# Two modulation chunks computed between the gate tiles instead of in the K stage of a hybrid attention step

## The chip, the cores and the metric

The kernel runs as one program on the 8 cores of a Trainium2 chip, each core on its own block of the tokens, with no exchange between cores. The time is the device time of the slowest core, in microseconds (us). Each core has TensorE (PE, with its weight loads PEld), VectorE (DVE), ScalarE (ACT), GpSimd (POOL) and SyncE (SP), which here only issues transfers (DMA) from the memory in HBM to the core's SBUF.

## The reference

One layer of a diffusion backbone: a modulation from the conditioning vectors, three token mixers on one normalised input, gates, an output projection, then a gated feed-forward layer. What matters here:

```python
m = jax.nn.silu(cond) @ w_mod + b_mod          # cond: 2 vectors of 1024; m: 6 * 1024 each
shift1, scale1, gate1, shift2, scale2, gate2 = split(m, 6)
h = rmsnorm(x, norm1_g) * (1 + scale1) + shift1
q, k, v, p_in, c_in, g_in = split(h @ w_in)
y_a, y_b, y_c = attention(q, k, v) @ w_oa, pool(p_in) @ w_ob, conv(c_in) @ w_oc
gates = sigmoid(g_in + b_gate)                 # 3 * 1024 columns
x = x + gate1 * ((gates[0] * y_a + gates[1] * y_b + gates[2] * y_c) @ w_out)
h2 = rmsnorm(x, norm2_g) * (1 + scale2) + shift2
x = x + gate2 * ((silu(a) * b) @ w_down),  a, b = split(h2 @ w_gu)
```

`w_mod` is 1024 x 6144, so the modulation is 12 chunks of 512 columns. Chunks 8 and 9 hold `scale2`, which is first needed after the output projection.

## The kernel before

**Units.** All weights are streamed in units of 128 x 1024 floats (512 KB), one transfer each. A unit is one output tile of a projection (`v`, `k`, `q`, `gate`, ...) or a quarter of a modulation chunk (`mod`, q, r with r = 0 to 3). `UNITS` is the order of the transfers, `MADE` the order in which PE uses them; SP issues the loads strictly in the order of `UNITS` (L385). Raw weights stand in a ring of 6 slots. Before SP issues a load it waits until the unit 6 places ahead in the list has left its slot:

```python
before = RAW_BEFORE[u]
if before is not None:
    sp.wait_ge(*(low_at(before) if is_split(before) else done(before)))
```

Projection units are **split**: ACT rounds the raw weights to a high part (`upper`, L811), DVE subtracts it to get the low part (`lower`, L1067), and after `lower` the raw slot is free. `upper` and `lower` work three split units ahead of PE, in a ring of four. Modulation units are **plain**: PE reads the raw slot itself (`mod_unit`, L460), so the slot is free only when PE is done with the unit.

**A modulation chunk.** Four units of four small matmuls (128 x 32 weights, 256 columns, in the four column groups of the array) gather in one PSUM bank. ACT copies the bank to `mod_rows` (`copy_mod`, L827), PE transposes it back into the bank (`mod_turn`, L468), DVE adds the parts up (`mod_sum`, L1079, L1084), which frees the bank. `norm_gain` (L1091) makes `1 + scale2` times the norm's weights of chunks 8 and 9.

**Stages in order.** Input norm; V stage (`v` units 0 to 3) and K stage (`k` units 0 to 3), each a product of 48 matmuls with 352 columns (L491), with chunks 5 to 9 behind v0, v1, v2, v3 and k0 and each chunk's `mod_turn` one unit later; the V products are turned behind their units (`v_turn`, L537, L539). Then Q units, six mixer units (L568, L569), the **gate stage**, `mix`, `out`, feed-forward.

**The gate stage.** 24 gate units, here g0 to g23 (g N is `("gate", N // 3, N % 3)`), 16 matmuls each (L553, L554), in 10 steps s of `STEP_GATES = (3, 2, 2, 2, 2, 2, 2, 2, 3, 4)` gates. Attention head s is worked beside them: at the start of step s PE makes `scores(s)` (L583, L584), which must wait for `exponential(s - 1)` of ACT (L888, L889); `turn(s - 1)` (L604) stands behind the second gate of a step. At gate g the three engines run, in this order:

- ACT: `upper` of g + 3, copies of attention data, and at the first gate of a step `exponential(s)`, which waits for DVE's `maximum(s)`
- DVE: `lower` of g + 3, at the first gate of a step `maximum(s)` (L1163, L1164, L1166), at some gates small attention work, `gate_sum(g)` (L1124), two taps of the convolution (L1214)
- PE: gate g, then the attention work; gate g needs `gate_sum(g - 2)`, which frees its bank

Chunks 10 and 11 come behind the output projection, from six slots of their own and the ring.

Of the kernel before, what the change touches and what calls it, by code (L numbers as in the profile page):

```python
# [26 lines left out]
KD = D // P  # L27
# [3 lines left out]
PAIRS = NAW // P  # L31
# [64 lines left out]

K_CHUNKS = CHUNKS - 2
UNITS = chunk(0) + chunk(1) + KV[:TOGETHER] + chunk(2) + chunk(3)
# [10 lines left out]
UNITS += [("pool", 0, 0), ("pool", 1, 0), ("glu_gate", 0, 0), ("glu", 0, 0), ("glu_gate", 1, 0), ("glu", 1, 0)]  # L109
UNITS += [("gate", m, b) for m in range(KD) for b in range(3)]  # L110
MADE += UNITS[len(MADE):]
# [14 lines left out]
U_Q = AT["q", 0, 0]  # L126
U_GATE = AT["gate", 0, 0]
U_MIX = AT["mix", 0, 0]
U_OUT = AT["out", 0, 0]
# [26 lines left out]
STEP_GATES = (3, 2, 2, 2, 2, 2, 2, 2, 3, 4)  # L156
STEP_AT = [U_GATE + sum(STEP_GATES[:s]) for s in range(len(STEP_GATES) + 1)]

# [25 lines left out]
def build(nc, arrays):  # L184
# [4 lines left out]
    with ExitStack() as ctx:  # L189
# [165 lines left out]
        def done(u):  # L355

            return unit_done, MADE_AT[UNITS[u]] + 1
# [9 lines left out]
        def bank_of(kind, n):  # L367
            return {"kv": 2 * (n % 3), "mod": 6 + n % 2 if n < K_CHUNKS else 2 - n % 2, "own": 4 + n % 2, "out": 3 + n % 2, "down": 2 + n % 2}[kind]

        MIXER_BANK = {("pool", 0): 6, ("pool", 1): 7, ("glu_gate", 0): 0, ("glu", 0): 1, ("glu_gate", 1): 2, ("glu", 1): 3}  # L370

        with nc.Block() as block:
# [58 lines left out]
            def _(pe):  # L431
# [12 lines left out]
                def mod_unit(q, r):  # L444
                    u = AT["mod", q, r]
                    pe.wait_ge(*raw_at(u))
                    if r == 0 and q >= 2:

                        pe.wait_ge(mod_read, q - 1)
                    if r == 0 and q >= K_CHUNKS:  # L450

                        pe.wait_ge(mix_read, KD - 1)
                    if u == 0:
                        pe.wait_ge(stack_ready, 1)

                    for x in range(2):
                        for half in range(2):
                            at = GROUP * (2 * x + half)
                            w = slice(512 * x + 256 * half, 512 * x + 256 * (half + 1))
                            m = mm(ps[at:at + GROUP, bank_of("mod", q), 0:2 * P], stack[:, 2 * r + x, :], raw_of(u)[:, w],  # L460
                                   start=(r == 0), stop=(r == 3), tile_position=(0, at))
                    m.then_inc(unit_done, 1)
# [32 lines left out]

                def kv_product(n):
                    pe.wait_ge(*low_at(kv_unit(n)))
                    if n < PAIRS + 3:
                        pe.wait_ge(v_out, n - 2)
                    else:  # L500
                        pe.wait_ge(k_ready, n - PAIRS - 2)
                    kv_steps(n, range(KD))

# [229 lines left out]
                for n in range(2 * PAIRS):  # L733
                    if n < TOGETHER:
                        kv_steps(n, range(HALF_K, KD))
                    else:
                        kv_product(n)
                    if EARLY + n < K_CHUNKS:
                        for r in range(4):
                            mod_unit(EARLY + n, r)  # L740
                    if EARLY + n - 1 < K_CHUNKS:
                        mod_turn(EARLY + n - 1)
                    if n < PAIRS:
                        v_turn(n)
# [5 lines left out]
                for s in range(len(STEP_GATES)):  # L750
                    if 0 < s < HEADS:
                        scores(s)
                    for n in range(STEP_GATES[s]):
                        own_unit(STEP_AT[s] + n, STEP_AT[s] + n - U_GATE + PAIRS)
                        if n == 0 and s == 0:
# [47 lines left out]
            def _(act):  # L803
# [188 lines left out]
                for s in range(len(STEP_GATES)):  # L992
                    for n in range(STEP_GATES[s]):
                        upper(STEP_AT[s] + n + AHEAD)
                        if n == 0 and s >= 2:
# [66 lines left out]
            def _(dve):  # L1062
# [134 lines left out]

                def gate_sum(u):
                    n = u - U_GATE
                    dve.wait_ge(*done(u))  # L1200
                    halves_sum(gates[:, n, :], bank_of("own", n + PAIRS)).then_inc(own_free, 1)
# [121 lines left out]
                for n in range(2 * PAIRS):  # L1323
# [4 lines left out]
                    if EARLY + n - 1 < K_CHUNKS:  # L1328
                        mod_sum(EARLY + n - 1)
                    if n == 7:  # L1330
                        norm_gain(1, SCALE2, "norm2_g", 9, range(KD))
                    if n < PAIRS:
# [22 lines left out]
                for s in range(len(STEP_GATES)):  # L1355
                    for n in range(STEP_GATES[s]):
                        lower(STEP_AT[s] + n + AHEAD)
                        if n == 0 and 0 < s < HEADS:
# [3 lines left out]
                        if n == 1 and s == 1:  # L1362
                            ctx_normalise()
                        gate_sum(STEP_AT[s] + n)
                        for j in range(TAPS_PER_UNIT * (STEP_AT[s] + n - U_GATE), min(TAPS_PER_UNIT * (STEP_AT[s] + n - U_GATE + 1), CONV_K)):
                            conv_tap(j)
# [270 lines left out]
```

## Time and profile before

| | |
|---|---|
| median of 3 runs | 432.74 us (432.69 to 433.34) |
| the profiled execution | 428.89 us |
| its slowest core (core 0), first to last instruction | 427.1 us |
| the other cores | 423.1 to 425.5 us |
| PE / DVE / ACT / POOL busy on core 0 | 385.3 / 295.3 / 215.0 / 128.5 us |
| mean granted TensorE clock of core 0 | 0.977 |

Times of the trace are counted from the core's first instruction. All rows are of core 0 where no other core is named. The chain of work that ended last is 71% PE, 13% DVE, 8% DMA and 5% ACT. PE's busy time counts pipelined matmuls whose ends are modelled, so a full PE is not at its peak, but an idle PE is idle.

### The profile page before, as it was taken

How to read it: one execution, taken by the hardware profiler on the slowest of the kernel's cores; microseconds unless marked ns; L12 is line 12 of the kernel's file. 1: busy time of each engine (PE TensorE's matmuls, PEld its weight loads, DVE VectorE, ACT ScalarE, POOL GpSimd, SP SyncE). 2: the span in 40 equal slices, each digit the busy share in tenths (PEclk: the TensorE clock that was granted, in tenths of full speed). 3: DMA queues.
4: the chain of work that ended last, by engine and by line, in shares of the span. 5: the costliest groups of instructions: out<-in, count | busy, mean ns of one | idle time of the engine just before them, and what ended most of it. 6: DMA issues, size and time to landing. Idle time of an engine off the chain costs nothing.

```text
span 427.1 us, 7767 instructions; the slowest of 8 cores (423.1 to 427.1 us)
## 1 busy us (share of the span) xinstructions
PE 385.3 (90%) x3020; PEld 360.2 (84%) x3020; DVE 295.3 (69%) x534; ACT 215.0 (50%) x387; POOL 128.5 (30%) x164
## 2 busy tenths in 40 slices
PE   0556999899999999889799989989999999999992
PEld 0225778788999999889699979879999999999992
DVE  0488643222279569989885789878988988877753
ACT  4417152222177455555378356486756666665530
POOL 0000031000020049999500005525464535422210
PEclk9985999999999999999999998999999999999998
DMA  7999899989558539555296999267888888768002
GB/s 182 329 292 328 249 330 300 320 312 266 196 169 230 214 108 306 172 185 164 87 315 235 307 323 332 92 246 252 266 265 299 250 271 255 253 209 296 0 2 61
DMA packets 32132, 98.97 MB, mean 232 GB/s; under 512 B 4576, under 2 KB 8800, under 8 KB 32096
## 3 DMA queue, kind: packets, MB, share of 16 engines
q1 hardware_dynamic: 30944, 96.64, 69.8%
q10 hardware_dynamic: 1152, 1.84, 1.4%
q8 instruction: 24, 0.39, 0.4%
q14 instruction: 12, 0.10, 0.1%
HBM read 97.68 MB, written 0.79 MB: 231 GB/s over the span
## 4 chain that ended last, share of the span: by engine, by line
PE 71%; DVE 13%; DMA 8%; ACT 5%; issue 2%; SPq 0%; DVEq 0%; ACTq 0%
PE ps L441 25%; PE ps L491 13%; PE ps L442 10%; DMA w_raw<-weights_dram 5%; PE ps L553 4%; DVE w_lo L1067 4%; PE ps L460 3%; PE ps L568 3%; PE ps L670 3%; DMA x<-xT_dram 2%; PE ps L554 2%; PE ps L477 2%; PE ps L569 2%; ACT w_hi L811 2%; PE ps L686 1%
## 5 line engine op out<-in xcount | busy, mean ns | idle before, releaser
L1067 DVE TENSOR_TENSOR w_lo<-w_raw,w_hi 128x1024 fp32r<-128x1024 f32 x88 | 109.3, 1248 | 27.6 <-ACT w_hi L811 26.9
L811 ACT ACTIVATE w_hi<-w_raw 128x1024 fp32r<-128x1024 f32 x88 | 91.4, 1055 | 34.5 <-PE ps L442 20.4
L441 PE MATMUL ps<-h_hi_lo,w_hi 128*128 128x320 f32 x352 | 91.2, 346 | 1.1 <-DVE h_hi_lo L1399 0.9
L442 PE MATMUL ps<-h_hi_lo,w_lo 128*128 128x160 f32 x352 | 83.0, 236 | 0.0
L441 PEld LDWEIGHTS ps<-h_hi_lo,w_hi 128*128 128x128 f32 x352 | 66.0, 187 | 2.0 <-issue 1.4
L442 PEld LDWEIGHTS ps<-h_hi_lo,w_lo 128*128 128x128 f32 x352 | 67.1, 191 | 0.0
L553 PE MATMUL ps<-x_mixers_hi_lo,w_hi 128*128 128x320 f32 x224 | 59.9, 348 | 0.2 <-DVE gates L1124 0.2
L491 PE MATMUL ps<-x_hi_lo,w_hi 128*128 128x352 f32 x256 | 54.2, 335 | 3.1 <-DVE x_hi_lo L1096 3.1
L554 PE MATMUL ps<-x_mixers_hi_lo,w_lo 128*128 128x160 f32 x224 | 53.0, 237 | 0.0
L491 PEld LDWEIGHTS ps<-x_hi_lo,w_hi 128*128 128x128 f32 x256 | 43.7, 195 | 5.5 <-issue 5.5
L441 PE MATMUL ps<-hidden_hi_lo,w_hi 128*128 128x320 f32 x176 | 46.2, 348 | 0.0
L554 PEld LDWEIGHTS ps<-x_mixers_hi_lo,w_lo 128*128 128x128 f32 x224 | 42.8, 191 | 0.0
L553 PEld LDWEIGHTS ps<-x_mixers_hi_lo,w_hi 128*128 128x128 f32 x224 | 42.1, 188 | 0.6 <-issue 0.3
L442 PE MATMUL ps<-hidden_hi_lo,w_lo 128*128 128x160 f32 x176 | 41.5, 236 | 0.0
L1067 DVE TENSOR_TENSOR w_lo<-w_raw_late,w_hi 128x1024 fp32r<-128x1024 f32 x28 | 34.8, 1242 | 8.5 <-ACT w_hi L811 8.4
L811 ACT ACTIVATE w_hi<-w_raw_late 128x1024 fp32r<-128x1024 f32 x28 | 29.2, 1055 | 12.0 <-PE ps L442 12.0
L442 PEld LDWEIGHTS ps<-hidden_hi_lo,w_lo 128*128 128x128 f32 x176 | 33.6, 191 | 0.0
L441 PEld LDWEIGHTS ps<-hidden_hi_lo,w_hi 128*128 128x128 f32 x176 | 33.0, 188 | 0.0
L1519 POOL TENSOR_TENSOR up_rows<-up_rows 128x160 f32<-128x160 f32 x22 | 17.9, 813 | 49.3 <-DVE up_rows L1124 49.3
L491 PE MATMUL ps<-x_hi_lo,w_lo 128*128 128x352 f32 x128 | 31.5, 328 | 0.0
L1509 POOL TENSOR_SCALAR x_normed<-x_own,gain 128x128 f32<-128x128 f32 (+1 forms) x16 | 11.8, 750 | 55.7 <-DVE x_own L1274 55.7
L460 PE MATMUL ps<-w_raw,silu_c_stack 128*32 128x256 f32 x328 | 22.7, 396 | 6.0 <-DMA w_raw<-weights_dram 5.9
(191 smaller groups left out, 679.5 us busy)
## 6 DMA issues: line engine op xcount, KB each, us to landing
w_raw<-weights_dram SPq DMA_DIRECT2D x133, 512.0 KB, 6.1
w_raw_late<-weights_dram SPq DMA_DIRECT2D x33, 512.0 KB, 5.0
x<-xT_dram SPq DMA_DIRECT2D x4, 832.0 KB, 10.7
w_raw_kept<-weights_dram SPq DMA_DIRECT2D x6, 512.0 KB, 9.7
bias<-rpb_dram ACTq DMA_DIRECT2D x8, 224.0 KB, 3.3
x_own<-xT_dram SPq DMA_DIRECT2D x1, 640.0 KB, 5.4
yT_dram<-x_normed SPq DMA_DIRECT2D x4, 160.0 KB, 2.2
past_k<-past_kT_dram SPq DMA_DIRECT2D x1, 512.0 KB, 10.0
```

What stands on the lines that cost most here:

```text
L441: mm(out[:, 0:2 * NO], wh, rows[:, 0:2 * NO], start=first, stop=False)
L442: return mm(out[:, 0:NO], wl, rows[:, 0:NO], start=False, stop=last)
L460: m = mm(ps[at:at + GROUP, bank_of("mod", q), 0:2 * P], stack[:, 2 * r + x, :], raw_of(u)[:, w], start=(r == 0), stop=(r == 3), tile_posit ...
L491: m = mm(ps[:, bank + c, 0:HALF_T], w, X[:, a, k, EX + c * HALF_T:EX + (c + 1) * HALF_T], start=(k == 0 and part_ == 0), stop=(k == KD - 1 ...
L553: mm(out.rearrange("p (a n) -> p a n", a=2), wh, xm[:, k, :, 0:NO], start=(k == 0), stop=False)
L554: m = mm(out[:, 0:NO], wl, xm[:, k, 0, 0:NO], start=False, stop=(k == KD - 1))
L568: mm(out[:, 0:MT], wh, xm[:, k, a, :], start=(k == 0 and a == 0), stop=False)
L670: m = mm(ps[:, bank + b, 0:NO], raw_of(u)[:, tile(k)], rows[:, i, :], start=(i == 0), stop=(i == n - 1))
L811: nc.scalar.activation(hi[:, slot(u), :], raw_of(u), ACT.Copy).then_inc(hi_ready, 1)
L1067: nc.vector.tensor_tensor(lo[:, slot(u), :], raw_of(u), hi[:, slot(u), :].bitcast(F32), ALU.subtract).then_inc(lo_ready, 1)
L1509: m = nc.gpsimd.tensor_scalar(xn2[:, k, a:b], x1[:, k, a:b], gain[:, 1, k, j:j + 1], 0.0, ALU.mult, ALU.add)
L1519: nc.gpsimd.tensor_tensor(rows[:, 3, :], rows[:, 0, :], rows[:, 1, :], ALU.mult).then_inc(up_step, 1)
```

## The change

Chunks 8 and 9 leave the K stage (`K_CHUNKS` 10 to 8). Their eight units stand one by one behind gates 5, 6, 7, 8 (chunk 8, here m0 to m3) and 10, 11, 12, 13 (chunk 9, n0 to n3), both chunks in PSUM bank 2. `copy_mod`, `mod_turn` and `mod_sum` move to the gates named in the tables. n0 waits until `mod_sum(8)` has read the bank. `v_turn(3)`, which stood behind chunk 8 on PE, now stands between the halves of k0. `norm_gain` of `norm2_g` moves behind `mod_sum(9)`.

```diff
-K_CHUNKS = CHUNKS - 2
+K_CHUNKS, GATE_CHUNKS = 8, (8, 9)
+UNIT_BEHIND = dict(zip([("mod", q, r) for q in GATE_CHUNKS for r in range(4)], (5, 6, 7, 8, 10, 11, 12, 13)))
+COPY_AT = {9: 8, 14: 9}
+TURN_BEHIND = {9: 8, 14: 9}
+SUM_AT = {10: 8, 15: 9}
...
-UNITS += [("gate", m, b) for m in range(KD) for b in range(3)]
+for _g in range(3 * KD):
+    UNITS += [("gate", _g // 3, _g % 3)] + [unit for unit, g in UNIT_BEHIND.items() if g == _g]
...
@@ mod_unit (PE)
-                        pe.wait_ge(mod_read, q - 1)
-                    if r == 0 and q >= K_CHUNKS:
+                        pe.wait_ge(mod_read, q if q == GATE_CHUNKS[1] else q - 1)
+                    if r == 0 and q == GATE_CHUNKS[0]:
+
+                        pe.wait_ge(ctx_exp, 1)
+                    if r == 0 and q >= CHUNKS - 2:
...
@@ V and K stage (PE)
+                    elif n == PAIRS:
+                        kv_product(n, range(HALF_K))
+                        v_turn(PAIRS - 1)
+                        kv_steps(n, range(HALF_K, KD))
                     else:
-                        kv_product(n)
+                        kv_product(n, range(KD))
...
@@ gate stage (PE)
-                        own_unit(STEP_AT[s] + n, STEP_AT[s] + n - U_GATE + PAIRS)
+                        g = STEP_AT[s] + n
+                        own_unit(GATE_AT[g], g + PAIRS)
+                        for unit, behind in UNIT_BEHIND.items():
+                            if behind == g:
+                                mod_unit(unit[1], unit[2])
+                        if g in TURN_BEHIND:
+                            mod_turn(TURN_BEHIND[g])
...
@@ gate stage (ACT)
-                        upper(STEP_AT[s] + n + AHEAD)
+                        g = STEP_AT[s] + n
+                        if g in COPY_AT:
+                            copy_mod(COPY_AT[g])
+                        if g + AHEAD < 3 * KD:
+                            upper(GATE_AT[g + AHEAD])
...
@@ gate stage (DVE)
-                        lower(STEP_AT[s] + n + AHEAD)
+                        g = STEP_AT[s] + n
+                        if g in SUM_AT:
+                            mod_sum(SUM_AT[g])
+                            if SUM_AT[g] == 9:
+                                norm_gain(1, SCALE2, "norm2_g", 9, range(KD))
+                        if g + AHEAD < 3 * KD:
+                            lower(GATE_AT[g + AHEAD])
```

How the instructions then stand (line numbers of the changed kernel are some lines higher: L392 there is L385 here, L470 is L460, L478 is L468, L614 is L604, L593 is L583).

SP before, in the gate stage: the loads of g1 to g6, the load of `x_own`, g7 to g12, two stores, g13 to g23. Every load waits for a `lower`.

```order
L385 DMA w_raw<-weights_dram 128x1024 [waits w_lo_ready] x6
L418 DMA x_own<-xT_dram 128x8x160 [waits unit_done]
L385 DMA w_raw<-weights_dram 128x1024 [waits w_lo_ready] x6
L421 DMA new_kT_dram<-new_k 128x4x32 [waits k_hi_ready]
L423 DMA new_vT_dram<-new_v 128x4x32 [waits v_copied]
L385 DMA w_raw<-weights_dram 128x1024 [waits w_lo_ready] x11
```

SP in the changed kernel, from behind `x_own` on: g6, m1, g7, m2, g8; m3; the two stores; g9; g10; n0; g11; n1; g12; n2 and g13; n3; g14. Five of these, and three loads behind them, wait for `unit_done`, which is PE's own progress.

```order
L392 DMA w_raw<-weights_dram 128x1024 [waits w_lo_ready] x5
L392 DMA w_raw<-weights_dram 128x1024 [waits unit_done]
L428 DMA new_kT_dram<-new_k 128x4x32 [waits k_hi_ready]
L430 DMA new_vT_dram<-new_v 128x4x32 [waits v_copied]
L392 DMA w_raw<-weights_dram 128x1024 [waits w_lo_ready]
L392 DMA w_raw<-weights_dram 128x1024 [waits unit_done]
...
L392 DMA w_raw<-weights_dram 128x1024 [waits w_lo_ready] x2
L392 DMA w_raw<-weights_dram 128x1024 [waits unit_done]
L392 DMA w_raw<-weights_dram 128x1024 [waits w_lo_ready]
```

The load of g9 moved behind m3 (which waits until PE is done with m0) and the stores; the load of g14, the last row, moved behind n3 (which waits until PE is done with n0).

PE before, from the last matmuls of g14 to `scores(7)`:

```order
L553 MATMUL ps<-x_mixers_hi_lo,w_hi 128x320
L554 MATMUL ps<-x_mixers_hi_lo,w_lo 128x160
L604 MATMUL ps<-ident,prob 128x128 x6
L583 MATMUL ps<-k_hi,q_hi 128x448
L584 MATMUL ps<-k_hi,q_hi 128x256
```

PE in the changed kernel, from n3 over g14 (15 of its 16 rows left out) to `scores(7)`:

```order
L470 MATMUL ps<-w_raw,silu_c_stack 32x256 x4
L563 MATMUL ps<-x_mixers_hi_lo,w_hi 128x320
...
L478 MATMUL ps<-ident,mod_rows 128x128 x2
L614 MATMUL ps<-ident,prob 128x128 x6
L593 MATMUL ps<-k_hi,q_hi 128x448
```

`mod_turn(9)` now stands ahead of `turn(5)` and `scores(7)`; on ACT its `copy_mod(9)` stands behind `exponential(6)`.

DVE in the changed kernel, at g9 and g10: `lower` of g12, `maximum(4)` (three rows of it), the sum of g9 and its taps, then `mod_sum(8)`, then `lower` of g13.

```order
L1092 TENSOR_TENSOR w_lo<-w_raw,w_hi 128x1024
L1188 ISA prob,softmax_stats<-ps,bias 128x448
...
L1149 TENSOR_REDUCE gates<-ps 128x160
L1238 SCALAR_TENSOR_TENSOR conv<-conv_in,cols,conv 128x160
L1238 SCALAR_TENSOR_TENSOR conv_tap<-conv_in,cols,conv_tap 128x160
L1104 TENSOR_REDUCE mod<-ps 128x4 x2
L1109 TENSOR_TENSOR mod<-mod,cols 128x8
L1092 TENSOR_TENSOR w_lo<-w_raw,w_hi 128x1024
```

The rows L1104 and L1109 are new there; without them the taps of g9 were followed by `lower` of g13 at once.

## Rows read from the trace of the kernel before

**Rows 1.** Busy time by stage: us, each engine (instructions), PE clock, DMA share, GB/s.

```profile
79.00:125.00 46.00, 45.45 (x333) 42.73 (x334) 16.06 (x36) 12.65 (x26) 2.70 (x2) 1.00 0.74 241
154.30:234.60 80.30, 75.04 (x643) 72.89 (x642) 67.88 (x143) 47.76 (x102) 50.93 (x72) 1.00 0.64 207
```

**Rows 2.** The chain that ended last, V and K stage: start us, us, what.

```profile
88.97 1.86 PE ps L460 x32
90.83 0.37 PE ps L468 x2
...
91.86 7.75 PE ps L491 x48
99.61 1.86 PE ps L460 x32
101.47 0.37 PE ps L468 x2
101.84 7.76 PE ps L491 x48
109.82 15.21 PE ps L491 x96
```

**Rows 3.** What PE waited for in the gate stage: us in total, times, longest.

```profile
PE ps L583 <- ACT prob L889: 5.1, 3, 2.8
```

**Rows 4.** Timeline of the gate stage, PE, ACT and DVE: start us, us, what, [idle before].

```profile
171.66 0.60 PE L610 MATMUL ps<-ident,ctx_prob 128*128 128x128 f32 x4
...
175.98 1.04 ACT L811 ACTIVATE w_hi<-w_raw 128x1024 fp32r<-128x1024 f32 x1
...
177.05 1.22 DVE L1067 TENSOR_TENSOR w_lo<-w_raw,w_hi 128x1024 fp32r<-128x1024 f32 x1 [0.77 <-ACT w_hi L811]
...
190.56 0.52 DVE L1214 SCALAR_TENSOR_TENSOR conv_tap<-conv_in,cols,conv_tap 128x160 f32<-128x160 f32 x1
191.90 1.22 DVE L1067 TENSOR_TENSOR w_lo<-w_raw,w_hi 128x1024 fp32r<-128x1024 f32 x1 [0.82 <-ACT w_hi L811]
...
194.84 1.21 DVE L1067 TENSOR_TENSOR w_lo<-w_raw,w_hi 128x1024 fp32r<-128x1024 f32 x1
```

**Rows 5.** Weight loads, one alone and four in a row: issue ns, start; issue to landing.

```profile
L385 SPq DMA_DIRECT2D w_raw<-weights_dram x1: 352/352/352, 173.8 to 173.8; - x1
DMA to landing us min/median/max: 3.2/3.2/3.2
...
L385 SPq DMA_DIRECT2D w_raw<-weights_dram x4: 328/393/439, 89.6 to 90.9; - x4
DMA to landing us min/median/max: 4.9/6.4/8.0
```

**Rows 6.** SP's two stores in the gate stage: start us, us of issue.

```profile
166.41 0.64 SPq L421 DMA_DIRECT2D new_kT_dram<-new_k  x1
167.09 0.51 SPq L423 DMA_DIRECT2D new_vT_dram<-new_v  x1
```

**Rows 7.** A chunk's copy (all 12 grouped, mean ns) and its sum (K stage).

```profile
L827 ACT ACTIVATE mod_rows<-ps 128x256 f32<-128x256 f32 x12 | 4.6, 381 | 27.1 <-PE ps L460 18.0 <-PE ps L468 9.1
...
101.88 0.24 DVE L1079 TENSOR_REDUCE mod<-ps 128x4 f32<-128x8 f32 x2 [0.21 <-PE ps L468]
```

**Rows 8.** Timeline around `scores(7)`, PE and ACT.

```profile
203.86 0.82 PE L604 MATMUL ps<-ident,prob 128*128 128x128 f32 x6
...
207.23 0.19 ACT L889 ACTIVATION_READ_ACCUMULATOR prob<-ps,softmax_stats 128x1 f32 x1
...
207.47 0.47 PE L583 MATMUL ps<-k_hi,q_hi 128*128 128x448 f32 x1 [2.79 <-ACT prob L889]
```

**Rows 9.** Core 3, busy time and clock around its `scores(7)`, columns as in rows 1.

```profile
203.00:206.00 3.00, 0.36 (x4) 0.12 (x2) 2.97 (x8) 1.22 (x5) 2.78 (x4) 1.00 0.43 135
206.00:209.00 3.00, 2.96 (x15) 2.92 (x16) 2.31 (x6) 2.64 (x4) 2.81 (x3) 0.72 0.10 40
209.00:212.00 3.00, 3.00 (x18) 3.00 (x18) 3.00 (x8) 0.28 (x1) 0.00 (x0) 0.71 0.53 153
```

More of the change, by code:

```diff
@@ L127 @@
 U_GATE = AT["gate", 0, 0]
+GATE_AT = [AT["gate", g // 3, g % 3] for g in range(3 * KD)]
 U_MIX = AT["mix", 0, 0]
@@ L156 @@
 STEP_GATES = (3, 2, 2, 2, 2, 2, 2, 2, 3, 4)
-STEP_AT = [U_GATE + sum(STEP_GATES[:s]) for s in range(len(STEP_GATES) + 1)]
+STEP_AT = [sum(STEP_GATES[:s]) for s in range(len(STEP_GATES) + 1)]
 PLAIN = {u for u, unit in enumerate(UNITS) if unit[0] in ("mod", "mix")}
@@ L367, in bank_of @@
         def bank_of(kind, n):
-            return {"kv": 2 * (n % 3), "mod": 6 + n % 2 if n < K_CHUNKS else 2 - n % 2, "own": 4 + n % 2, "out": 3 + n % 2, "down": 2 + n % 2}[kind]
+            return {"kv": 2 * (n % 3), "mod": 6 + n % 2 if n < K_CHUNKS else 2 if n in GATE_CHUNKS else 2 - n % 2, "own": 4 + n % 2, "out": 3 + n % 2, "down": 2 + n % 2}[kind]
         MIXER_BANK = {("pool", 0): 6, ("pool", 1): 7, ("glu_gate", 0): 0, ("glu", 0): 1, ("glu_gate", 1): 2, ("glu", 1): 3}
@@ L494, in kv_steps, with kv_product @@
                         m.then_inc(unit_done, 1)
-                def kv_product(n):
+                def kv_product(n, ks):
                     pe.wait_ge(*low_at(kv_unit(n)))
@@ L501, in kv_product @@
                         pe.wait_ge(k_ready, n - PAIRS - 2)
-                    kv_steps(n, range(KD))
+                    kv_steps(n, ks)
                 def kv_together():
@@ L648, in pool_products @@
                     pe.wait_ge(mix_in, 16 * 9)
+                    pe.wait_ge(mod_read, CHUNKS - 2)
                     for t in range(2):
@@ L742, in _ @@
                         mod_turn(EARLY + n - 1)
-                    if n < PAIRS:
+                    if n < PAIRS - 1:
                         v_turn(n)
@@ L1196, in attended, with gate_sum @@
                     nc.vector.tensor_copy(ya[:, i, OL:NO], ps[:, 7, 2 * P:2 * P + OC]).then_inc(o_ready, 1)
-                def gate_sum(u):
-                    n = u - U_GATE
-                    dve.wait_ge(*done(u))
+                def gate_sum(n):
+                    dve.wait_ge(*done(GATE_AT[n]))
                     halves_sum(gates[:, n, :], bank_of("own", n + PAIRS)).then_inc(own_free, 1)
@@ L1329, in _ @@
                         mod_sum(EARLY + n - 1)
-                    if n == 7:
-                        norm_gain(1, SCALE2, "norm2_g", 9, range(KD))
                     if n < PAIRS:
@@ L1363, in _ @@
                             ctx_normalise()
-                        gate_sum(STEP_AT[s] + n)
-                        for j in range(TAPS_PER_UNIT * (STEP_AT[s] + n - U_GATE), min(TAPS_PER_UNIT * (STEP_AT[s] + n - U_GATE + 1), CONV_K)):
+                        gate_sum(g)
+                        for j in range(TAPS_PER_UNIT * g, min(TAPS_PER_UNIT * (g + 1), CONV_K)):
                             conv_tap(j)
```

## The prediction

> **What bounds the kernel now.** I read the busy time by stage first. In the V and K stage PE is full (45.45 of 46 us) and DVE is a third busy; in the gate stage PE still works 75.0 of 80.3 us, with DVE at 67.9, and the DMA engines at 0.64 of their time [rows 1]. So the K stage is PE's, and the gate stage is nearly PE's, with 5.3 us of idle time in it. Next the chain of waits. Chunk 8 stands on it for 1.86 us behind v3, chunk 9 for 1.86 us behind k0, and the turns of chunks behind them for 0.37 us each; no piece of the chain in this stretch is a transfer [rows 2]. Then the waits of PE in the gate stage: 5.1 of the 5.3 us idle are three waits, each of `scores(s)` for the exponential of the head before [rows 3]. Last the timeline of ACT and DVE there, which says why the exponential is late. DVE runs from the `lower` of one gate to the next with one gap a step, of 0.8 us, ahead of the second `lower`: it waits for ACT's `upper`, which itself stands behind the exponential [rows 4]. So the gate stage turns on a ring of work, `maximum`, exponential, `upper`, `lower`, sum, taps, `lower`, `maximum`, and what delays a weight in it delays the step. The reader should see that PE has room in this stage and that ring has none.
>
> **What the K stage gives back.** The two chunks are 2 x 1.86 us. With them go the turn behind k0, 0.37 us, and the one behind k1, which is what lies between the end of k1 at 101.84 + 7.76 = 109.60 and k2 at 109.82: 0.22 us [rows 2]. That is 4.3 us. `v_turn(3)` stays as long as it was. Its new place has to leave DVE time for V's copies and for `lower` of k1 before k0 ends: the second half of k0 is 3.9 us of PE [rows 2], one `lower` is 1.2 us [rows 4], so the move is hidden as long as the copies stay under 2.7 us. The loads of k0 and later ones come earlier in the list by four or eight places, so no weight is missing. Everything behind moves up by 4.3 us. The clock times below are those of the profile before, with this shift left out.
>
> **What the units cost PE.** A unit is a quarter of 1.86 us, 0.47 us; eight are 3.7 us and two turns 0.74. m0 and m1 fall into the wait ahead of `scores(3)`, n0 into that ahead of `scores(5)`, n3 into that ahead of `scores(7)`; the rest makes PE late by a part of its lead over DVE. I take nothing for them; the bound above is 4.5 us (a rival below).
>
> **What they cost the ring of raw slots.** This is the term I trust most for the direction. Before, every load in this stage waited for a `lower`, nine gates ahead of use. Now a load six places behind a plain unit waits until PE is done with that unit, and the loads behind it queue on SP.
>
> *g9.* The load of m3 waits for PE to finish m0, which follows g5: 171.66 + 0.47 = 172.13 [rows 4]. SP issues m3 (0.35 us), then the two stores, which take 0.64 and 0.51 us and small gaps [rows 5, 6], so g9 is issued about 173.8. Alone in the queue a load landed after 3.2 us; in a row of four the landings went from 89.6 + 4.9 to 90.9 + 8.0, 1.5 us apart [rows 5]. Both ways g9 lands at 177.0. ACT took it up at 175.98 [rows 4]. The least is +1.0 us, and with the first landing of the row of four, 4.9 us, it is +2.7. I take 1.3: nothing but m3 and one bias load is in flight, so the lone load is nearer. DVE's gap before `lower` of g9 shows that it waits for just this [rows 4].
>
> *g14.* n0 needs the bank that `mod_sum(8)` reads. DVE gets there when the taps of g9 end, at 190.56 + 0.52 = 191.08 [rows 4]; two reductions take 0.24 [rows 7], n0 0.47, so SP is released at 191.8. It issues n3, then g14. g14 lands 3.2 + 1.5 us later, 196.5; `upper` takes 1.04, so `lower` of g14 starts at 197.6 and not at 194.84 [rows 4, 5]: +2.8 us at least, +4.5 with the slower landing. I take 3.2 for the semaphores and a bias load on the way. The other gates come through: g11 and g15 are issued 3 us and more before an `upper` that is itself late by now, g12 has the ACT wait for `maximum(4)` to lie in, and g10 and g13 have no unit of PE to wait for that ends late.
>
> One page has another price for these landings. The Trainium skill (DMA: Bandwidth & Descriptors, Anatomy of one DMA) fits a transfer by a fixed 2.0 us and its bytes at 436 GB/s, measured on GpSimd's queue. For 512 KB an estimate from it is 3.2 us alone, as the row has it, and 1.2 us, not 1.5, for one queued behind; by that the sum would be 0.3 us lower. The rows decide, since they are from this queue.
>
> **What chunk 9 costs at `scores(7)`.** `exponential(6)` ended at 207.42 and `scores(7)` began at 207.47 [rows 8]. Now `copy_mod(9)` (0.38 us [rows 7]) stands behind that exponential, and `mod_turn(9)` (0.37 us [rows 2]) and `turn(5)` (0.82 us to its last end [rows 8], some 0.6 of issue) stand ahead of `scores(7)`. `turn(5)` lay in the wait before. That is 0.38 + 0.37 + 0.6 = 1.3 us, at most 1.6; nothing if PE were later than ACT for another reason. From there to the end of the stage PE waits for nothing but 0.2 us, so the delay stays. `copy_mod(8)` and `mod_sum(8)` lie in gaps (ACT's wait for `maximum(4)`, DVE's 0.82 us ahead of `lower` of g13 [rows 4]); `mod_sum(9)` and the gain delay DVE by less than PE is late by then. The cover gone, each would add about 0.5 us.
>
> **The sum.** -4.3 + 1.3 + 3.2 + 1.3 = +1.5 us. The profiled execution took 428.89 us for a span of 427.1, so this is 430.4 for one like it; its median stands 3.85 us higher, and I add the difference to the median: 432.74 + 1.5 = 434.2 us. With all terms at their ends it is +0.6 to +4.5.
>
> **Rivals.**
>
> *The weights are in time (faster).* The place is the load of g14: if it lands within 194.84 - 1.04 - 191.8 = 2.0 us of SP's release, and g9 at once, the stage loses only the 1.3 us at `scores(7)`, and the time is 432.74 - 3.0 = 429.7. If only g9 is late it is 431.0. Every load in rows 5 took 3.2 us or more, which speaks against; for it speaks that ACT and DVE have gaps of 0.8 us a step, and that POOL's work, which slows some of DVE's, isn't shifted with the delay.
>
> *PE becomes the bound.* PE is busy 75.0 of 80.3 us [rows 1]; if its 4.5 us all add and the ring hides behind them, the K stage's gain comes back whole: 432.74 - 4.3 + 4.5 = 432.9. Against it: the units stand where PE waited [rows 3].
>
> *The clock falls (slower still).* On core 0 the wait of 2.79 us ahead of `scores(7)` left the clock at full [rows 8], but core 3 idled longer (0.36 us busy of 3) and then was granted 0.72 and 0.71 over the next two stretches of 3 us, so a part of them at 1.2 GHz and not at 2.4 [rows 9]. In the changed kernel PE waits there for the copy, and waits at n0 too. The two stretches lose 0.28 x 3 + 0.29 x 3 = 1.7 us of PE's work; I take 1.5, since a little of it may lie in waits. From there the stage is PE's: 432.74 + 1.5 + 1.5 = 435.7. The Trainium skill (TensorE: Matmul & The Clock Gate, Part 1) has an array that idles fall back to the half rate; core 3 agrees, core 0 doesn't.
>
> **How the numbers follow.** The sum as worked out: 0.40, at +0.6 to +2.4 us. The clock as well: 0.20. The weights in time: 0.25, of it 0.17 for both and 0.08 for g14 alone. PE as the bound: 0.15. A difference under 0.2% (0.87 us) can't be told from none here. Faster takes the third case, 0.25; the same takes the fourth and the low end of the first, 0.20; slower the rest, 0.55. The range runs from 431.2, which leaves out the case where both weights are in time, to 436.8, the clock's case with the slower landings. The likeliest case alone is 433.3 to 435.1.
>
> **What would show it.** In the profile after: k2 starts 4.3 us earlier against v3's end; ACT's `upper` of g9 and of g14 wait for a DMA of `w_raw`, 1 us and 3 us; PE waits for `mod` (DVE) at n0 by about 1 us; `scores(7)` starts 1.3 us behind its exponential, with PE waiting for `mod_rows` ahead of it; the gate stage is about 86 us long on core 0. I am wrong if no `upper` there waits for a transfer, or if the stage grows by less than 4.3 us.

## The result, and the profile after

The changed kernel took **441.15 us** (median of 4 runs, 440.79 to 442.61) where the kernel before took 432.72: a ratio of 1.0183, 95% interval 1.0139 to 1.0226. That is +8.4 us where +1.5 was forecast and +4.1 was the upper end of the range. Three later comparisons gave 1.0117, 1.0174 and 1.0158, so the change costs some 5 to 8 us. Executions in which one die ran at a lower granted clock throughout, and took over 1.5% longer, are left out of every time and ratio. The profiled execution took 441.14 us; its slowest core is core 1 with 439.3 us, and core 0 has 431.3.

The chain that ended last shows the K stage of core 0 as forecast: k0's two halves with `v_turn(3)` between them, and k1 to k3 behind in one piece, with no chunk and no `mod_turn`, which answers to [rows 2]. Columns: start us, us, what.

```profile
78.29 0.64 PE ps L470 x8
78.93 0.37 PE ps L478 x2
79.30 0.44 PE ps L547 x4
79.95 7.76 PE ps L501 x48
87.93 3.81 PE ps L501 x24
91.73 0.44 PE ps L547 x4
92.39 27.16 PE ps L501 x168
```

From the first matmul of v0 to the last of k3 core 0 takes 83.5 us instead of 87.6. The gate stage gives it back twice. Its windows on core 0, columns as in [rows 1] (the V and K stretch, then the gate stage from the last mixer matmul to the last gate matmul):

```profile
73.56:119.56 46.00, 44.98 (x305) 43.48 (x304) 16.38 (x30) 13.05 (x28) 2.71 (x2) 1.00 0.59 177
150.59:239.00 88.41, 81.86 (x710) 76.08 (x709) 67.25 (x150) 48.61 (x104) 48.47 (x72) 0.98 0.76 237
```

88.4 us instead of 80.2, and PE idles 6.5 us of it. Core 1 takes 92.9. What was waited for there, on core 1 (total us, times, longest):

```profile
DVE w_lo L1092 <- ACT w_hi L832: 20.9, 10, 6.6
ACT w_hi L832 <- DMA w_raw<-weights_dram: 20.4, 5, 8.1
...
PE ps L630 <- DVE inverse_sums_wide L1214: 4.8, 1, 4.8
...
PE ps L470 <- DVE mod L1104: 2.8, 1, 2.8
```

On core 0 of the kernel before ACT waited for no transfer in this stage, and PE's waits were the 5.1 us of [rows 3]. Now weights are late, ACT stands for them, DVE for ACT, PE for DVE. Which ones are late is in ACT's timeline (core 0; the four `upper` are those of g9, g10, g12 and g14; the last field is the idle time before the row, and its releaser):

```profile
176.47 1.06 ACT L832 ACTIVATE w_hi<-w_raw 128x1024 fp32r<-128x1024 f32 x1 [4.26 <-DMA w_raw<-weights_dram]
...
179.65 1.06 ACT L832 ACTIVATE w_hi<-w_raw 128x1024 fp32r<-128x1024 f32 x1 [1.64 <-DMA w_raw<-weights_dram]
...
187.47 1.06 ACT L832 ACTIVATE w_hi<-w_raw 128x1024 fp32r<-128x1024 f32 x1 [1.97 <-DMA w_raw<-weights_dram]
...
199.59 1.06 ACT L832 ACTIVATE w_hi<-w_raw 128x1024 fp32r<-128x1024 f32 x1 [6.53 <-DMA w_raw<-weights_dram]
```

The prediction had g9 and g14 and said that g10 and g12 come through. SP and the DMA engines around g9 (core 0: SP's timeline; then the load of g9, issue in ns and landing in us; then bytes moved in 40 slices of 0.3 us from 166 to 178 us):

```profile
168.58 0.33 SPq L392 DMA_DIRECT2D w_raw<-weights_dram  x1
168.96 0.43 SPq L428 DMA_DIRECT2D new_kT_dram<-new_k  x1
169.43 0.51 SPq L430 DMA_DIRECT2D new_vT_dram<-new_v  x1
169.98 8.97 SPq L392 DMA_DIRECT2D w_raw<-weights_dram  x5
```

```profile
L392 SPq DMA_DIRECT2D w_raw<-weights_dram x1: 672/672/672, 170.0 to 170.0; - x1
...
DMA to landing us min/median/max: 6.5/6.5/6.5
```

```profile
GB/s 0 0 0 0 0 0 0 0 0 0 0 96 55 246 382 328 259 322 249 190 161 7 96 287 273 396 376 336 411 405 408 394 402 381 451 341 382 273 232 109
DMA packets 1771, 2.47 MB, mean 206 GB/s; under 512 B 1131, under 2 KB 1259, under 8 KB 1769
```

For 3.3 us nothing moves: SP stands behind m3, which waits until PE is done with m0. Then m3, two stores and g9 go out together. g9 is issued 1.4 us behind m3 and lands after 6.5 us (8.0 on core 1), where a lone load took 3.2 [rows 5].

The last thing to see is TensorE's clock. Core 1, PE's two long waits (behind g7 for the inverse sums, which stand on DVE behind `lower` of g9; and at n0 for `mod_sum(8)`), and the windows of 3 us around them:

```profile
182.37 0.47 PE L630 MATMUL ps<-ident,inverse_sums_wide 128*128 128x128 f32 x1 [4.77 <-DVE inverse_sums_wide L1214]
...
198.20 1.08 PE L470 MATMUL ps<-w_raw,silu_c_stack 128*32 128x256 f32 x8 [2.78 <-DVE mod L1104]
```

```profile
177.00:180.00 3.00, 0.59 (x9) 0.11 (x8) 0.00 (x0) 0.55 (x1) 2.75 (x7) 1.00 0.95 313
180.00:183.00 3.00, 0.62 (x2) 0.35 (x3) 2.39 (x7) 1.73 (x3) 2.83 (x5) 0.57 1.00 385
183.00:186.00 3.00, 3.00 (x13) 3.00 (x14) 2.97 (x8) 1.25 (x5) 2.83 (x5) 0.50 0.27 111
195.00:198.00 3.00, 0.42 (x4) 0.22 (x2) 2.97 (x7) 2.16 (x5) 2.86 (x4) 0.92 0.34 76
198.00:201.00 3.00, 2.80 (x16) 1.97 (x17) 2.90 (x9) 0.00 (x0) 2.78 (x4) 0.50 0.02 5
201.00:204.00 3.00, 3.00 (x13) 2.91 (x12) 0.55 (x2) 0.00 (x0) 2.11 (x3) 0.50 0.84 235
```

Behind each wait PE is granted 0.50 to 0.57, the lower level of 1.2 GHz or nearly so, over stretches of 6 us, and makes 13 to 16 matmuls in 3 us where it is busy.

**Where the stage loses it.** The end of `gate_sum(g)` on DVE, counted from the last mixer matmul, is a clock of the stage that every kernel has. Each number is the median over eight cores of one profiled execution, worked out from those rows:

```
gate_sum of                   g5    g6    g9    g10   g11   g12   g15   g23
before                       20.8  24.7  35.3  39.3  42.7  46.2  59.0  80.6
before, second profile       20.8  24.7  35.6  39.6  43.3  46.7  59.6  82.0
changed, first profile       20.8  29.5  42.3  47.5  54.3  57.7  69.2  90.9
changed, second profile      20.8  29.3  42.2  47.2  54.4  57.9  69.4  91.0
changed, third profile       21.2  29.8  42.9  47.8  55.8  59.4  70.9  92.8
changed, fourth profile      20.8  29.4  42.6  47.6  55.3  58.7  70.2  91.9
no loads (e2)                20.8  24.8  35.3  39.4  42.7  46.2  60.5  81.5
loads three later (e3)       20.8  24.8  35.3  39.3  42.6  46.1  59.4  81.1
stores later (e4)            20.8  26.5  39.2  43.2  51.2  54.7  66.4  87.9
chunk 8 later (e7)           20.8  24.8  36.8  47.3  51.6  55.0  66.5  88.9
chunk 9 later (e8)           20.8  29.0  40.3  43.9  49.2  52.9  64.5  86.4
loads one later (e9)         20.8  24.8  35.6  39.6  43.0  47.0  60.5  81.9
chunk 9 a gate on (e10)      20.8  29.0  40.8  44.4  49.7  54.7  65.7  87.3
waits filled (e14)           20.8  29.5  41.4  47.0  52.9  56.4  67.9  89.5
```

Against the first profile of before, the four profiles of the changed kernel lose 4.6 to 5.1 us at g6 (`lower` of g9 stands ahead of that sum), 2.2 to 2.6 more by g9 (`lower` of g12), 0.8 to 1.2 at g10, 3.5 to 4.7 at g11 (`lower` of g14), and gain 1.1 to 1.3 back behind. Up to g5 all are alike within 0.4 us.

### The profile page after: what moved, and what is told of

Read it like the earlier page. It is cut to its first block, busy times and chain, and to the rows that moved or that the text cites. A ratio compares the mean times of both kernels' runs of the same rounds, so it can differ in the third digit from the quotient of the medians.

```text
span 439.3 us, 7767 instructions; the slowest of 8 cores (428.4 to 439.3 us)
## 1 busy us (share of the span) xinstructions
PE 394.3 (90%) x3020; PEld 367.9 (84%) x3020; DVE 293.2 (67%) x534; ACT 215.0 (49%) x387; POOL 125.0 (28%) x164
## 4 chain that ended last, share of the span: by engine, by line
PE 75%; DMA 12%; DVE 6%; ACT 4%; issue 2%; SPq 1%; DVEq 0%; ACTq 0%
PE ps L448 24%; PE ps L501 13%; PE ps L449 10%; DMA w_raw<-weights_dram 10%; PE ps L563 7%; PE ps L578 3%; PE ps L681 3%; PE ps L470 3%; PE ps L564 3%; DMA x<-xT_dram 2%; PE ps L579 2%; PE ps L487 2%; PE ps L697 1%; DVE w_lo L1092 1%; ACT w_hi L832 1%
## 5 line engine op out<-in xcount | busy, mean ns | idle before, releaser
L832 ACT ACTIVATE w_hi<-w_raw 128x1024 fp32r<-128x1024 f32 x88 | 91.6, 1055 | 57.7 <-DMA w_raw<-weights_dram 22.4
L563 PE MATMUL ps<-x_mixers_hi_lo,w_hi 128*128 128x320 f32 x224 | 62.9, 360 | 0.0
L564 PE MATMUL ps<-x_mixers_hi_lo,w_lo 128*128 128x160 f32 x224 | 54.2, 242 | 0.0
L563 PEld LDWEIGHTS ps<-x_mixers_hi_lo,w_hi 128*128 128x128 f32 x224 | 44.0, 196 | 0.9 <-issue 0.7
L564 PEld LDWEIGHTS ps<-x_mixers_hi_lo,w_lo 128*128 128x128 f32 x224 | 44.6, 199 | 0.0
L470 PE MATMUL ps<-w_raw,silu_c_stack 128*32 128x256 f32 x328 | 24.1, 400 | 10.6 <-DMA w_raw<-weights_dram 7.8
L1547 POOL TENSOR_TENSOR up_rows<-up_rows 128x160 f32<-128x160 f32 x22 | 17.9, 812 | 49.3 <-DVE up_rows L1149 49.3
```

The source lines that it names most:

```text
L563: mm(out.rearrange("p (a n) -> p a n", a=2), wh, xm[:, k, :, 0:NO], start=(k == 0), stop=False)
L564: m = mm(out[:, 0:NO], wl, xm[:, k, 0, 0:NO], start=False, stop=(k == KD - 1))
L832: nc.scalar.activation(hi[:, slot(u), :], raw_of(u), ACT.Copy).then_inc(hi_ready, 1)
L1547: nc.gpsimd.tensor_tensor(rows[:, 3, :], rows[:, 0, :], rows[:, 1, :], ALU.mult).then_inc(up_step, 1)
```

## The experiments

All ratios are to the kernel before on the same chip, with 95% intervals.

**The kernel before, again** (e1), no edit.

> The kernel before, once more, for a second profile of it. Its first profiled execution was 428.9 us and showed full clock from 42 to 245 us on every core, while the median of its other executions is 432.7 us; the changed kernel's profile showed two stretches of some 14 us at a granted clock of 0.81 (from 134 us and from 246 us). Theory 'clock' (the change brings these stretches about): this profile has none of them, and 428.9 us was chance. Theory 'clock is not the change's' (they come in any execution, and the first profile was one without): this profile shows one or two such stretches, is 432 to 433 us long, and the 3.85 us between the two executions of before are their price.

0.9994 (0.9972 to 1.0017). The profiled execution took 432.3 us; mixer units take 29.4 and mix units 17.4 us on all cores, as in the first profile, with no stretch at 0.81. So two profiles of before lack these stretches, and their absence does not explain the 428.9 us of the first: the ten executions here lie between 429.6 and 432.8. Full clock on every core, as the text above has it for the first profile, is not so: core 3 was at 0.72 and 0.71 from 206 to 212 us [rows 9].

**No loads** (e2). Chunks 8 and 9 are not loaded:

```diff
-    UNITS += [("gate", _g // 3, _g % 3)] + [unit for unit, g in UNIT_BEHIND.items() if g == _g]
+    UNITS += [("gate", _g // 3, _g % 3)]
...
+                        g = UNIT_BEHIND["mod", q, r] + 1
+                        pe.wait_ge(*low_at(GATE_AT[g]))
+                        rows = hi[:, slot(GATE_AT[g]), :].bitcast(F32)
...
```

> The changed kernel without the eight transfers of chunks 8 and 9: their matmuls stand at the same places and read the high part of the next gate's weights, so scale2 comes out of other numbers than it should. All of PE's, ACT's and DVE's work stays, and the ring of raw slots is that of the kernel before. Theory 'ring' (the loss is the loads that queue on SP behind units which PE frees late) and theory 'bandwidth' (the loss is 4.2 MB more to move in this stage, two cores at a time): 428 to 431 us, the forecast without its terms for g9 and g14 (432.7 - 4.3 + 1.3 = 429.7), gate stage near 81 us. Theory 'PE' (the extra matmuls, turns and lower clock are the loss): 437 to 441 us.

**0.9890** (0.9854 to 0.9925), 427.0 us; gate stage 79.5 to 80.8 us. `scale2` and what depends on it come out wrong, as they must. 'PE' is out: all matmuls, turns and copies are there, and the stage is as long as before. The loss is the loads. By the ratio this kernel gains 4.7 us on the kernel before, about the K stage's 4.3, where the text above expected 3.0: the 1.3 us for `scores(7)` are not there.

**Loads three gates later** (e3, and again as e12).

```diff
+LATER = 3
...
-    UNITS += [("gate", _g // 3, _g % 3)] + [unit for unit, g in UNIT_BEHIND.items() if g == _g]
+    UNITS += [("gate", _g // 3, _g % 3)] + [unit for unit, g in UNIT_BEHIND.items() if g + LATER == _g]
...
```

> The changed kernel with each chunk unit's load three gates later in SP's list (m0 behind g8 instead of behind g5, and so on), PE's order as it is: the unit lands about when PE comes to it, and its slot is free when the load six places on is due anyway. As many bytes as in the changed kernel. Theory 'ring': nearly all of the loss in the gate stage is gone, 430 to 433 us, and no `upper` waits over 1 us for a transfer from g9 to g15. Theory 'bandwidth': as slow as the changed kernel within 2 us, 439 to 443 us. Theory 'PE': 437 to 443 us.

**0.9922** (0.9895 to 0.9948), 427.8 us beside 431.0 for the kernel before; 'ring' had 430 to 433. As many bytes as the changed kernel, the stage at 0.86 of the DMA engines instead of 0.76, and yet 10 us faster: 'bandwidth' is out. It is the order. Core 0 of the second run of it (e12), the gate stage's window, then DVE's waits for ACT and PE's longest wait there:

```profile
148.40:228.93 80.53, 79.67 (x710) 74.47 (x709) 68.09 (x150) 48.62 (x104) 50.74 (x72) 1.00 0.86 259
```

```profile
DVE w_lo L1095 <- ACT w_hi L835: 7.3, 9, 1.3
...
PE ps L473 <- DVE mod L1107: 0.9, 1, 0.9
```

PE is busy 79.7 of 80.5 us: the units lie in the 5.3 us that it idled before [rows 1], to the last of them. ACT no longer waits for a transfer. Core 0 of the changed kernel made the same 710 matmuls in 88.4 us: of the 7.9 us more, 5.7 are idle time and 2.2 are busy time, at a granted 0.98.

**Stores later** (e4).

```diff
-                    if u == U_GATE + 12:
+                    if u == GATE_AT[23]:
```

> The changed kernel with the two stores of new_k and new_v, which stand on SP right ahead of the load of g9, moved behind the load of g23. Nothing else is moved. Theory 'stores' (g9 lands 8.0 us after its issue on core 1 because 128 KB in packets under 512 B go ahead of it on the same queue, at 33 to 76 GB/s): g9 lands 2 to 4 us earlier, 437 to 439 us. Theory 'ring' alone: the stores cost SP's 1.2 us only, and most of it comes back at g14: 440 to 441 us.

1.0089 (1.0065 to 1.0114), 435.7 us. `gate_sum(6)` is 2.9 us earlier (26.5 for 29.4), and on core 0 `upper` of g9 waits less than half as long:

```profile
176.24 1.06 ACT L832 ACTIVATE w_hi<-w_raw 128x1024 fp32r<-128x1024 f32 x1 [1.82 <-DMA w_raw<-weights_dram]
```

```profile
L392 SPq DMA_DIRECT2D w_raw<-weights_dram x2: 328/380/432, 170.8 to 171.2; - x2
...
DMA to landing us min/median/max: 3.7/4.4/5.0
```

m3 lands after 3.7 us and g9 after 5.0 instead of 6.5, issued 0.4 us behind m3 instead of 1.4: the two stores cost g9 2.5 us, 1.0 in SP's issue and 1.5 in the queue. They are 128 KB in over 1,000 packets under 512 B (1131 in the stretch above, 75 in one as long here). Here 128 KB of them cost the load behind 1.5 us, as much as a load of 512 KB does [rows 5]. The Trainium skill (DMA: Bandwidth & Descriptors, Why small descriptors are slow) gives each packet a fixed cost on the way through a DMA engine; the row agrees in direction, and no run here separates that cost from others.

**The changed kernel, again** (e5), **and both edits** (e6: loads three later and stores later).

> The changed kernel once more, on the chip of the runs it stands beside, as their measure and for a second profile. The first comparison gave a ratio of 1.0183 to the kernel before; the same ratio is 438.9 us where the kernel before takes 431.0. Its first profile had two stretches of 14 us at a granted clock of 0.81, in the mixer units (31.0 instead of 29.4 us on cores 0 to 3) and in the mix units (19 to 20 instead of 17.4 us). If the change brings them, they are here again; if they are chance, mixer and mix units take 29.4 and 17.4 us here and the ratio is nearer 1.010 to 1.013.

> The loads three gates later (as in the run of that kind before, 0.9922 of the kernel before) and the two stores behind the load of g23 as well. Theory 'ring': the stores cost only because a late g9 stood behind them; with the loads in time SP is ahead of need and they cost nothing, so 0.990 to 0.994. Theory 'stores' (they hold up the queue whatever stands there): up to 2 us more are saved, 0.986 to 0.989.

e5: 1.0117 (1.0074 to 1.0161), mixer and mix units 29.4 and 17.4 us, no stretch at 0.81. e6: 0.9871 (0.9833 to 0.9910). Its middle lies where 'stores' put it, but its interval overlaps those of e3 and e12, and the gate stage is no shorter: 80.4 us by the median of the cores, beside 80.0 and 80.5. So the stores cost nothing that can be measured once the loads are in time.

**One chunk's loads later** (e7: chunk 8's; e8: chunk 9's).

```diff
+LATER = {8: 3, 9: 0}
...
-    UNITS += [("gate", _g // 3, _g % 3)] + [unit for unit, g in UNIT_BEHIND.items() if g == _g]
+    UNITS += [("gate", _g // 3, _g % 3)] + [unit for unit, g in UNIT_BEHIND.items() if g + LATER[unit[1]] == _g]
...
```

> The changed kernel with only m0 to m3 (chunk 8) loaded three gates later; n0 to n3 stay where the change put them. The two stores come to stand behind the load of g10, so they don't stand ahead of g9 either. Prices by the prediction: g9's 1.3 us come back, g14's 3.2 stay. By the waits of the changed kernel's profile (g9 late by 5.8, g10 1.3, g12 3.6, g14 8.1 us on core 1, which partly come one out of the other): if the two chunks' losses add, about half of the 11 us between the changed kernel and the one with all loads later is gone, 432 to 434.5 us where before is 431; if g14's loss is only the first one passed on, nearly all is gone, 428 to 430 us.

> The changed kernel with only n0 to n3 (chunk 9) loaded three gates later; m0 to m3 and the stores stay where the change put them. If the losses add: g9 to g12 stay late by 5 to 6 us, the rest is gone, 433 to 435 us where before is 431. If g14's loss is only the first one passed on: as slow as the changed kernel within 1.5 us, 437 to 439 us. By the prediction's prices (g9 1.3, g14 3.2): below 431 us.

e7: 1.0100 (1.0064 to 1.0136); e8: 1.0048 (1.0016 to 1.0079). Each chunk alone costs a good part of it: gate_sum(23) is 6.9 us (e7, chunk 9 still early) and 4.4 (e8, chunk 8 still early) behind the second profile of before, both together 9 to 11. The two nearly add up, but e7's is no pure price of g14: with chunk 8 shifted it is g13 whose load waits for n0, and the step of g10 loses 6.5 us. The prediction's prices are refuted by e8, which was to be below 431.

**One gate later** (e9): `LATER = 1`.

> The changed kernel with each chunk unit's load one gate later in SP's list (m0 behind g6, and so on), instead of three. Theory 'distance': in the changed kernel a load that waits for PE at a unit is wanted by ACT one gate (some 3.4 us) later, and release, issue and landing take 3.6 to 6 us; two gates are 6.9 us, so one place is enough and nearly all the loss is gone: 0.990 to 0.996 of the kernel before. If the slots must be free before PE gets to the unit at all, about half of the loss stays: 1.000 to 1.006.

**0.9920** (0.9895 to 0.9945), 428.4 us. 'Distance' holds: one place in SP's list is the difference between 1.0158 (the mean of the four ratios of the changed kernel) and 0.9920.

**Chunk 9 a gate on** (e10).

```diff
-UNIT_BEHIND = dict(zip([("mod", q, r) for q in GATE_CHUNKS for r in range(4)], (5, 6, 7, 8, 10, 11, 12, 13)))
-COPY_AT = {9: 8, 14: 9}
-TURN_BEHIND = {9: 8, 14: 9}
-SUM_AT = {10: 8, 15: 9}
+UNIT_BEHIND = dict(zip([("mod", q, r) for q in GATE_CHUNKS for r in range(4)], (5, 6, 7, 8, 11, 12, 13, 14)))
+COPY_AT = {9: 8, 15: 9}
+TURN_BEHIND = {9: 8, 15: 9}
+SUM_AT = {10: 8, 16: 9}
```

> The changed kernel with chunk 9's units behind g11 to g14 instead of g10 to g13 (its copy, turn and sum one gate later too, loads where its units are). n0 then comes after `mod_sum(8)` has read the bank, so PE doesn't wait for it. Theory 'bank' (g14 is late because n0 waits for the sum, by 2.8 to 4.3 us in the profiles): gate_sum(11) comes some 3 us earlier and the ratio falls from 1.0117 to about 1.004 to 1.007. Theory 'distance': g15 now stands one gate behind the end of n0 as g14 did, and is as late: 1.009 to 1.013.

1.0065 (1.0030 to 1.0099). The ratio is where 'bank' put it, but the table says that the reason is another: n0 no longer waits, yet from g10 to g12 the stage loses 3.5 us to before, about as much as the changed kernel (3.4 to 4.8). What is won is won earlier, 1.5 us at g9 and as much again at g10, against the first profile of the changed kernel: the load of g12 now stands behind one that waits for m2 and no longer waits for m3, a gate later. 'Distance' is right for the loads behind n0, and n0's wait for the bank is a small part.

**All three** (e11: loads three later, stores later, chunk 9 a gate on).

> A version to beat both: loads three gates later, the stores behind the load of g23, chunk 9's units one gate on so that n0 doesn't wait for the bank. PE's waits in the gate stage were 1.0 us with the loads three gates later, 0.8 of it at n0. Theory 'PE is the bound there now': 0.985 to 0.990, the gate stage 79.5 to 80.5 us. If ACT and DVE's ring is still the bound: as the run it stands beside, with the loads later alone.

> The loads three gates later and nothing else, again, to stand beside the version with all three edits on one chip: 0.987 to 0.994 of the kernel before. If it is within 0.3% of that version, the stores and n0's wait cost nothing once the loads are in time.

e11 0.9894 (0.9861 to 0.9926), e12 0.9900 (0.9860 to 0.9940). No difference: PE is the bound of the stage in both. The loads later alone are the version that beats both kernels, by some 1% to before.

**The changed kernel a third and fourth time** (e13, e15).

> The changed kernel a third time. The first comparison gave 1.0183 at mean granted clocks of 0.959 to 0.963, the second 1.0117 at 0.971 to 0.974. If the stretches at a granted clock of 0.81 in the mixer and mix units come with the change, they come in some executions here and the ratio lies between the two; if they were of that occasion, all executions are at 0.970 to 0.976, mixer and mix units take 29.4 and 17.4 us in the profile, and the ratio is 1.010 to 1.014.

> The changed kernel a fourth time, to stand beside the run with filled waits on one chip: 1.012 to 1.018 of the kernel before, the gate stage 87 to 94 us by core, the longer ones at a granted clock under 0.97.

e13: 1.0174 (1.0129 to 1.0219); e15: 1.0158 (1.0113 to 1.0204). No stretch at 0.81 in mixer and mix units, and yet as slow as the first time: the stretches of the first profile are not the answer, against my expectation. The gate stage is: over the four profiles it takes 86.6 to 88.5 us on the 11 cores whose granted clock in it is 0.98 or more, and 89.0 to 93.8 on the 21 others.

**Waits filled** (e14). Matmuls that nobody reads stand in PE's two long waits:

```diff
+                def fill(bank, at, count):
+                    for _ in range(count):
+                        mm(ps[:, bank, at:at + P], ident[:, :], ident[:, :], start=(bank == 7), stop=(bank == 7), skip_group_check=True)
...
+                        if g == 10:
+                            pe.wait_ge(o_ready, 1)
+                            fill(7, 0, 10)
...
+                        if g == 7:
+                            fill(2, 3 * P, 18)
```

> The changed kernel with work that nobody uses put into PE's two long waits: 18 matmuls of 128 x 128 behind m2 (ahead of `turn_sums`, where PE idled 4.8 us for the lower part of g9) and 10 ahead of n0 (where it idled 2.8 us for `mod_sum(8)`), some 3.6 and 2.1 us by 0.2 us each. Behind both waits the profiles of the changed kernel show a granted clock of 0.50 to 0.7 over 3 to 6 us on about five of eight cores, and the gate stage is 4 us longer on those (92.0 us by median) than on the others (88.1). Theory 'clock' (the fall of the clock is on the path of the slow cores): the clock stays at 1.00 there, no core's gate stage is over 89.5 us, and the ratio to the kernel before is 1.005 to 1.010. Theory 'transfers only' (the slow cores are slow because their transfers land later, and the clock falls beside that): the gate stage still reaches 92 us and the ratio is 1.012 to 1.018, as without the extra work.

1.0133 (1.0087 to 1.0179), beside e15's 1.0158. The 18 matmuls took 4.3 us and the 10 2.4. Core 1, two of the windows shown above for the changed kernel:

```profile
183.00:186.00 3.00, 2.94 (x27) 2.44 (x29) 2.97 (x8) 0.39 (x2) 2.83 (x4) 1.00 0.48 169
...
198.00:201.00 3.00, 3.00 (x28) 2.47 (x27) 2.32 (x4) 0.00 (x0) 2.78 (x4) 1.00 0.87 328
```

The clock stays at 1.00 on seven cores through the stage, and the stage's median falls from 90.8 us in e15 (89.8 to 91.6 in the four profiles) to 88.4, gate_sum(11) by 2.4 us. So the clock's fall is on the path of the stage. Six cores are under 89.5 us as expected, two are not: core 2 has 90.4 at full clock, and core 7 has 93.0 (granted 0.98). Core 7, the slowest of this execution, is the one on which ACT waited longest for transfers in the stage (17.9 us in total, 12.2 to 16.2 on the others), and its V and K stage had taken 87.9 us already, where the medians of the four profiles are 83.5 to 84.4. That may be why the time moved so little: the interval of the ratio overlaps e15's, so that the whole kernel gains from the filling is not shown. Both theories hold for a part.

## Why the prediction was wrong

The direction, the K stage's 4.3 us and the place of the loss were right; the size of the loss was not, +5.8 us forecast for the gate stage and 9 to 12 found (medians of the cores: 79.5 and 80.9 us in two profiles of before, 89.8 to 91.6 in four of the changed kernel).

- **K stage, -4.3 us.** Right: the medians over the cores from v0 to k3 are 87.4 and 88.0 us in two profiles of before, 83.5 to 84.4 in four of the changed kernel.
- **Units on PE, nothing.** Right: e2, e3 and e12 have them all in a stage as long as before.
- **g9, +1.3 us: the step that failed.** SP's release and the stores' issue were priced rightly (on core 0 g9 was issued 19.4 us behind the last mixer matmul, 19.3 forecast), and the landing was taken from a lone load, 3.2 us, since "nothing but m3 and one bias load is in flight". The stores were in flight too, in the same queue, and it took 6.5. Measured: +4.6 to +5.1 us at `gate_sum(6)`, of it 2.9 the stores (e4). The two stores had been read as two lines of issue time, not as a transfer. The other 1.8 us are there without the stores: right behind m3 g9 lands after 5.0 us (e4), where the lone load that the forecast held nearer gives 172.5 + 3.2 = 175.7, in time for 175.98.
- **"The other gates come through".** Failed for g12: +2.2 to +2.6 us by `gate_sum(9)`, a term put at nothing. The text let g12's `upper` lie in ACT's wait for `maximum(4)`. But on DVE that `maximum` stands behind `lower` of g12, as the rows of the order show, so a late g12 delays it and there is no wait to lie in. Its load waits for m3, behind g8, and ACT wants it one gate later, at g9: the same distance of one gate as for g9 and g14. The prediction priced that distance at g9 and g14 alone.
- **g14, +3.2 us.** Right in size: the step from g10 to g11 loses 3.5 to 4.7 us, and 2.6 with the waits filled. In part that is luck: the sum went by n0's wait for the bank, and without that wait e10 loses about as much from g10 to g12.
- **`scores(7)`, +1.3 us.** The mechanism is there: on core 0 `exponential(6)` ends at 211.20 and `scores(7)` starts at 212.47, behind the rows that were named. It costs 0.1 us: the step from `gate_sum(14)` to `gate_sum(15)` takes 3.7 us in the changed kernel and 3.6 in before.

```profile
211.62 0.44 PE L478 MATMUL ps<-ident,mod_rows 128*128 128x128 f32 x2 [1.17 <-ACT mod_rows L848]
211.89 0.82 PE L614 MATMUL ps<-ident,prob 128*128 128x128 f32 x6
212.47 0.45 PE L593 MATMUL ps<-k_hi,q_hi 128*128 128x448 f32 x1
```

- **"The clock falls", a rival at 0.20 and +1.5 us.** It happened, at other places: behind PE's waits for the late weights and for `mod_sum(8)`. 29 of the 32 cores of the four profiles were below 1.00 in the gate stage, 21 of them at 0.93 to 0.96; in the two profiles of before it was 9 of 16, one of them as low as 0.96. I had put the fall into a case of its own, though the waits that bring it were terms of the sum. Two cores of one execution show about what each part is worth. The gate stage of cores 1 and 0 in the fourth profile, columns as in [rows 1]:

```profile
151.60:238.88 87.28, 80.31 (x710) 74.53 (x709) 67.23 (x150) 48.68 (x104) 48.81 (x72) 1.00 0.76 239
152.71:244.88 92.17, 84.44 (x709) 78.21 (x709) 67.86 (x150) 48.81 (x104) 47.53 (x72) 0.94 0.73 225
```

  At full clock (core 1) PE is busy 80.3 us, about as with the loads later (79.7 in e12), and idles 7.0: with late weights and no fall the stage is 87.3 us long, and 86.6 to 87.6 on all three cores of that kind. Core 0, at 0.94, is busy 4.1 us longer and idles 0.8 longer. The filled waits of e14 gave back 2.4 us of the median. The Trainium skill (TensorE: Matmul & The Clock Gate, Part 1) has an array that idles fall back to the half rate; core 1 of the first profile agrees, at 0.50 behind waits of 4.8 and 2.8 us, and core 0 of before, with 2.79 us [rows 8], does not.
- **The weights in time, PE as the bound** were the other rivals. The changed kernel is neither. With the loads later the weights are in time and PE is full, at 427 to 428 us (e3, e12), where the rivals gave 429.7 and 432.9.
- **The low end of the sum**, +0.6, does not follow from its terms: 1.0 + 2.8 + 1.3 - 4.3 is +0.8.

Still open is what sets which cores' transfers land latest: it changes from one execution to the next.

## What to carry to other kernels

A slot that is read late holds back the load that follows it: in an in-order list, put a unit that its last reader frees late some places further behind. Here three gates, as far as the other units are taken up ahead, and one gate did equally well, and turned 1.6% slower into 0.8% faster with the same work. When a load is pushed behind other transfers, price them as transfers in its queue and not only as issue time. And a wait of several us on TensorE can have two prices, the wait and what the clock loses behind it.

## What the runs showed of the hardware that I had not expected

In the first profile of the changed kernel the cores of one die were granted 0.81 for some 15 us, with PE full, in the mixer units, and two of the other die for 6.5 us; all eight were again for 15 to 16 us around the mix units. One window on core 0, and the same one in its second profile:

```profile
138.00:141.00 3.00, 3.00 (x20) 3.00 (x19) 0.64 (x1) 1.39 (x2) 0.00 (x0) 0.81 0.55 171
```

```profile
138.00:141.00 3.00, 3.00 (x23) 3.00 (x22) 1.52 (x4) 1.06 (x1) 0.64 (x1) 1.00 0.43 137
```

A mean of 0.81 over whole windows is neither of the two levels, 1.2 and 2.4 GHz. The Trainium skill (TensorE: Matmul & The Clock Gate, Seeing it yourself) has a current limiter that takes a whole die to 13/16 of the clock; the four cores of the first die at 0.81 agree with that figure, the other die, with two cores at 0.81 and two at 1.00 in the mixer units, does not agree with a whole die. In the 16 other profiles the same matmuls ran without such a stretch on all eight cores, so it does not come every time. That this limiter is the cause here is not shown. It cost 1.6 us in the mixer units of the four cores and 1.7 to 2.8 in the mix units of all eight.
